# Decoder trunk: the output projection of the attention heads as seven block products

**Profiler page.** One profiled execution on the slowest core, in us unless ns is written; L12 is line 12 of the kernel. 1 busy time (PEld: TensorE's weight loads), 2 busy tenths in 40 slices (PEclk: granted clock), 3 DMA queues, 4 the chain that ended last, 5 costly groups with the idle time before them and its releaser, 6 DMA issues. The chain is left out here.

```text
span 3075.9 us, 40324 instructions
## 1 busy us (share of the span) xinstructions
PE 2955.4 (96%) x14940; PEld 2453.7 (80%) x14940; DVE 2197.4 (71%) x3590; ACT 1478.5 (48%) x2469; POOL 708.6 (23%) x390
## 2 busy tenths in 40 slices
PE   8998889999999999999999989899999999999998
PEld 6797876788877888888877978668888788888877
DVE  7778887343469999988548688763443899998783
ACT  6378766433353333344325787663343533334442
POOL 1121036221221222201222200652213222222021
PEclk9999999999999999999999999999999999999999
DMA  7555730432342222264355477104416222224542
GB/s 235 172 145 141 156 101 18 136 130 76 77 94 83 82 83 83 82 223 140 113 136 145 112 181 157 45 27 154 138 41 137 55 83 83 83 85 151 168 131 75
DMA packets 314050, 350.32 MB, mean 114 GB/s; under 512 B 21872, under 2 KB 244592, under 8 KB 313344
## 3 DMA queue, kind: packets, MB, share of 16 engines
q1 hardware_dynamic: 298912, 314.20, 35.3%
q0 software_dynamic: 6656, 16.78, 2.9%
q10 hardware_dynamic: 8288, 16.78, 1.7%
HBM read 270.04 MB, written 111.21 MB: 124 GB/s over the span
## 5 line engine op out<-in xcount | busy, mean ns | idle before, releaser
L1033 POOL TENSOR_TENSOR w_lo<-raw,w_hi 128x1024 fp32r<-128x1024 f32 (+4 forms) x124 | 268.0, 2167 | 831.1 <-ACT w_hi L1123 829.5
L2438 PE MATMUL ps<-xs_hi,w_hi 128*128 128x512 f32 (+2 forms) x1328 | 412.0, 391 | 12.6 <-ACT relu_b L1338 6.2
L2438 PE MATMUL ps<-xs_lo,w_hi 128*128 128x512 f32 (+2 forms) x1328 | 410.4, 390 | 0.0
L2438 PE MATMUL ps<-xs_hi,w_lo 128*128 128x512 f32 (+2 forms) x1328 | 409.8, 390 | 0.0
L2438 PEld LDWEIGHTS ps<-xs_hi,w_hi 128*128 128x128 f32 (+2 forms) x1328 | 246.1, 187 | 71.6 <-ACT relu_b L1338 7.6
L2438 PEld LDWEIGHTS ps<-xs_lo,w_hi 128*128 128x128 f32 (+2 forms) x1328 | 248.3, 187 | 54.1
L2438 PEld LDWEIGHTS ps<-xs_hi,w_lo 128*128 128x128 f32 (+2 forms) x1328 | 248.3, 187 | 54.2
L1077 POOL TENSOR_SCALAR p_a<-p_a,rca 128x1024 f32<-128x1024 f32 (+7 forms) x96 | 179.0, 1874 | 402.8 <-DVE rca L2062 402.6
L2728 PE MATMUL ps<-xs_hi,w_hi 128*128 128x512 f32 x672 | 262.7, 391 | 7.8 <-DVE w_lo L2282 4.4
L2729 PE MATMUL ps<-xs_lo,w_hi 128*128 128x512 f32 x672 | 262.2, 390 | 0.0
L2730 PE MATMUL ps<-xs_hi,w_lo 128*128 128x512 f32 x672 | 262.1, 390 | 0.0
(11 more groups left out here) (380 smaller groups left out, 6866.8 us busy)
## 6 DMA issues: line engine op xcount, KB each, us to landing
raw<-in_w_gu SPq DMA_DIRECT2D x48, 512.0 KB, 4.6
act_spill<-cv SPq DMA_DIRECT2D x44, 512.0 KB, 5.9
raw<-in_w_in SPq DMA_DIRECT2D x32, 512.0 KB, 5.8
qk_spill<-t_hi SPq DMA_DIRECT2D x24, 512.0 KB, 3.4
qk_spill<-t_lo SPq DMA_DIRECT2D x24, 512.0 KB, 3.6
k_b<-qk_spill SPq DMA_DIRECT2D x32, 384.0 KB
gate_e<-in_w_gu SPq DMA_DIRECT2D x20, 512.0 KB, 4.0
up_e<-in_w_gu SPq DMA_DIRECT2D x20, 512.0 KB, 5.3
```

Source lines behind the costliest of these rows:

```text
L1033: nc.gpsimd.tensor_tensor(w_lo[s][:, w], raw[s][:, w], w_hi[s][:, w].bitcast(f32), ALU.subtract).then_inc(lo_done, 1)
L2438: ins = M(dst[0:c, a:b], w[s][:, k * c:(k + 1) * c], xt[:, a:b], start=(at == 0 and w is w_hi and part == 0), stop=(at == kc - 1 and w is ...
```

**Timings so far.**

| | us |
|---|---|
| median of 3 runs | 3081.16 (3080.09 to 3081.71) |
| the profiled execution | 3077.7 |
| its span in the profile | 3075.9 |
| TensorE matmul (PE) busy | 2955.4, 96% |
| TensorE weight load (PEld) busy | 2453.7, 80% |
| VectorE (DVE) busy | 2197.4, 71% |
| ScalarE (ACT) busy | 1478.5, 48% |
| GpSimd (POOL) busy | 708.6, 23% |

**Task.**

```python
def reference(x, mem, positions, ...):
    h = x
    for l in range(DEPTH):                      # DEPTH = 2
        xn = _rms_norm(h, mix_norm_g[l])
        proj = xn @ w_in[l]
        ...
        mixed = jnp.concatenate([out_a.reshape(b, s, -1), out_b.reshape(b, s, -1)], axis=-1)
        h = h + mixed @ w_out[l]                # (1024 x 1024) @ (1024 x 1024)
        h = h + _memory_attention(_rms_norm(h, mem_attn_norm_g[l]), _rms_norm(mem, mem_norm_g[l]),
                                  w_q_mem[l], w_kv_mem[l], w_o_mem[l])
        h = h + _conv_glu(_rms_norm(h, ffn_norm_g[l]), w_gate_up[l], conv_w[l], conv_b[l], w_down[l])
    return _rms_norm(h, final_norm_g)
```

**Change tried.** The output projection becomes seven products of 512 x 512 weight blocks with 512 x 512 blocks of `mixed`, by the tables of the down projection. Each product has 4 steps of 12 matmuls: 28 steps, 336 matmuls for each layer. Five further details:

- Of the seven weight blocks, four are sums of two blocks formed in DRAM beforehand (`rows_o`, `cols_o`: copies issued from SyncE's queue beside the projection units `rb` to `qb`, additions issued by GpSimd behind the `vb` units). Two are plain blocks. The last is a difference, which GpSimd forms in `raw` from a second load.
- A load is now 512 KB for two steps, 14 loads for each layer in place of 8, and 2 second loads.
- The sums of blocks of `mixed` are formed by GpSimd (products 2, 3, 6) and VectorE (4, 5), then split by ScalarE and VectorE. On each engine the order within a step is fixed: weights before the operand, sums before low parts.
- The results are added into `out_acc` (two quadrants) and `xs_raw` (the two others), loaded from `h_spill`; the quadrants in `xs_raw` are complete after product 3, are stored to `h_spill`, split over the last eight steps, and read back into `h_t` later.
- The first query unit takes its 16 half chunks in two groups, the early quadrants and then the late ones; the squares for the norm move behind the first query units.

```diff
-    u += [("out", m, KC, P) for m in range(KC)]
+    u += [("out", m, KC, P) for m in range(2 * NPR)]
...
+KO = KC // 2
+DIFFERENCE_AT = {4 * NPR - 5: 2 * NPR - 2, 4 * NPR - 3: 2 * NPR - 1}
+SQUARES_AT = {0: [2, 3, 4], 1: [5, 6, 7]}
+NO = NPR * KO
+OUT_AT = [n if n < NO - KO else 2 * n - (NO - KO) for n in range(NO)]
+QUERY_AT = [NO - KO + 1 + 2 * i if i < KO else NO + i for i in range(2 * KC)]
+BY_POOL = (2, 3, 6)
+OUT_POOL = [n for n in range(2 * KO, NO) if n // KO in BY_POOL]
+OUT_DVE = [n for n in range(2 * KO, NO) if n // KO not in BY_POOL]
+EARLY = [(k, int(k < KO)) for k in range(KC)]
+LATE = [(k, int(k >= KO)) for k in (0, 1, 4, 5, 2, 3, 6, 7)]
+COPY_AT = {("rb", 1): 0, ("qb", 0): 1, ("qb", 1): 2, ("qb", 2): 3}
+ADD_AT = {("vb", (0, 0)): 0, ("vb", (0, 1)): 1, ("vb", (1, 0)): 2, ("vb", (1, 1)): 3}
...
-    j += [("unit", U_AT["out", m]) for m in range(KC)]
+    j += [("O", p, i) for p in range(NPR) for i in range(2)]
...
-MEMORY = [("qm", 0), ("ssqc", 1), ("qm", 1), ("qm", 2), ("SM", 0), ("qm", 3), ("qm", 4), ("SM", 1), ("qm", 5), ("qm", 6), ("qm", 7)]
+MEMORY = [("qm", 0), ("qm", 1), ("qm", 2), ("ssqc", 1), ("SM", 0), ("qm", 3), ("qm", 4), ("SM", 1), ("qm", 5), ("qm", 6), ("qm", 7)]
...
+        out_acc = at("out_acc", [P, 2, KO, HALF], f32, AB)
...
+        def out_block(part, n):
+
+            return (xs_hi, xs_lo, xs_raw)[part][:, KO + n % KO, HALF:T]
+
+        def mixed_block(b, j):
+
+            a = HALF * (b[2] == "2")
+            return mixed[:, KO * (b[1] == "2") + j, a:a + HALF]
+
+        def out_source(n):
+
+            p, j = divmod(n, KO)
+            return mixed_block(DN_PRODUCTS[p][0], j) if p < 2 else out_block(2, n)
...
+            def copy_out_weights(m):
+
+                l, r, c = now["layer"], slice(P * m, P * m + P), slice(2 * P * m, 2 * P * m + 2 * P)
+                sp.dma_start(rows_o[l, r, :], w_out[l, r, :]).then_inc(pre_copy, 16)
+                sp.dma_start(cols_o[l, c, :], w_out[l, c, 0:HALF]).then_inc(pre_copy, 16)
+
+            def load_out_weights(u, s):
+
+                l, (p, jj) = now["layer"], divmod(u, 2)
+                r0, r1 = slice(2 * P * jj, 2 * P * jj + 2 * P), slice(P * KO + 2 * P * jj, P * KO + 2 * P * jj + 2 * P)
+                left, right = slice(0, HALF), slice(HALF, D)
+                src = (rows_o[l, r0, left], rows_o[l, r0, right], w_out[l, r0, left], w_out[l, r1, right],
+                       cols_o[l, r0, :], cols_o[l, r1, :], w_out[l, r0, left])[p]
+                if u == 0:
+                    after_out(sp, pre_sum, 16 * 2 * KO)
+                sp.dma_start(raw[s][:, :].rearrange("p (k c) -> p k c", c=HALF), src.rearrange("(k p) c -> p k c", p=P)).then_inc(w_dma[s], 16)
+                if p == NPR - 1:
+                    wait_full(sp, ("VA", 0))
+                    sp.dma_start(out_second(u), w_out[l, r1, right].rearrange("(k p) c -> p k c", p=P)).then_inc(d2_dma[u % 2], 16)
...
+            def sum_out_weights(m):
+
+                l, r, c = now["layer"], slice(P * m, P * m + P), slice(2 * P * m, 2 * P * m + 2 * P)
+                if m == 0:
+                    after_out(pool, pre_copy, 16 * 2 * KO)
+                pool.dma_start(rows_o[l, r, :], w_out[l, P * (KO + m):P * (KO + m + 1), :], accum_op=ALU.add, max_dma_last_dim=4096).then_inc(pre_sum, 16)
+                pool.dma_start(cols_o[l, c, :], w_out[l, c, HALF:D], accum_op=ALU.add, max_dma_last_dim=4096).then_inc(pre_sum, 16)
+
+            def out_sum(n):
+
+                if n not in OUT_POOL:
+                    return
+                (b0, b1, sign), j = DN_PRODUCTS[n // KO], n % KO
+                wait_out(pool, n - KO)
+                nc.gpsimd.tensor_tensor(out_block(2, n), mixed_block(b0, j), mixed_block(b1, j),
+                                        ALU.add if sign > 0 else ALU.subtract).then_inc(sum_pool, 1)
+
+            def out_weights_lo(g, m):
+
+                s, w = g % 2, slice(HALF * (m % 2), HALF * (m % 2) + HALF)
+                pool.wait_ge(hi_done, splits(g, m % 2))
+                nc.gpsimd.tensor_tensor(w_lo[s][:, w], raw[s][:, w], w_hi[s][:, w].bitcast(f32), ALU.subtract).then_inc(lo_done, 1)
+
+            def out_difference(g, u):
+
+                s = g % 2
+                pool.wait_ge(w_dma[s], 16 * (g // 2 + 1))
+                after_out(pool, d2_dma[u % 2], 16)
+                block = raw[s][:, :].rearrange("p (k c) -> p k c", c=HALF)
+                nc.gpsimd.tensor_tensor(block, block, out_second(u), ALU.subtract).then_inc(ddiff_done, 1)
...
+                    kind, i = UNITS[n % U][0:2]
+                    if kind == "out" and i >= 2:
+                        for m in (2 * i, 2 * i + 1):
+                            if m in DIFFERENCE_AT:
+                                u = DIFFERENCE_AT[m]
+                                out_difference(l * U + U_AT["out", u], u)
+                            out_sum(m)
+                            out_weights_lo(l * U + n, m)
+                    else:
+                        split_lo(l * U + n)
+                    if (kind, i) in ADD_AT:
+                        sum_out_weights(ADD_AT[kind, i])
...
+                def out_hi(n):
+
+                    if n >= NO:
+                        return
+                    if n // KO == 1:
+                        wait_out(act, n - KO)
+                    elif n in OUT_POOL:
+                        after_out(act, sum_pool, OUT_POOL.index(n) + 1)
+                    else:
+                        after_out(act, dsum_done, OUT_DVE.index(n) + 1)
+                    A(out_block(0, n), out_source(n), ACT.Copy).then_inc(xhi_done, 1)
+
+                def out_weights_hi(m):
+
+                    u, part = divmod(m, 2)
+                    g = l * U + U_AT["out", u]
+                    s, w = g % 2, slice(HALF * part, HALF * part + HALF)
+                    act.wait_ge(w_dma[s], 16 * (g // 2 + 1))
+                    if u >= 2 * NPR - 2:
+                        after_out(act, ddiff_done, u - (2 * NPR - 2) + 1)
+                    wait_out(act, m - 4)
+                    A(w_hi[s][:, w], raw[s][:, w], ACT.Copy).then_inc(hi_done, 1)
+
+                def early_high(b):
+
+                    after(act, back_dma[1], 16 * (3 + b[0] // KO))
+                    A(half_of(xs_hi, b), half_of(xs_raw, b), ACT.Copy, scale=packs[:, l, G_MQ + b[0]:G_MQ + b[0] + 1]).then_inc(xhi_done, 1)
+
                 wait_drained(act, ("VA", 0))
-                for k in OUT_ORDER[3:]:
-                    A(xs_hi[:, k, :], mixed[:, k, :], ACT.Copy).then_inc(xhi_done, 1)
+                wait_drained(act, ("SA", 0, 1, 3))
+                wait_full(act, a_transposes(*units[-1])[-1])
+                early = [(slice(0, KO), slice(HALF, T)), (slice(KO, KC), slice(0, HALF))]
+                late = [(slice(0, KO), slice(0, HALF)), (slice(KO, KC), slice(HALF, T))]
                 split_hi(U_AT["out", 1])
-                for n, k in enumerate(OUT_ORDER):
-                    after(act, xlo_done, KC + n + 1)
-                    after(act, back_dma[n % 2], 16 * (n // 2))
-                    act.dma_start(h_t[:, k, :], h_spill[k, :, :]).then_inc(back_dma[n % 2], 16)
+                for i, (ks, t) in enumerate(late):
+                    act.dma_start(out_acc[:, i, :, :], h_spill[ks, :, t].rearrange("k p t -> p k t")).then_inc(back_dma[0], 16)
+
+                def memory_high(i):
+
+                    after(act, kv_in[i], 16)
+                    for k in (0, 4):
+                        A((km_hi, vm_hi)[i][:, k:k + 4, :], kv_raw[:, i, k:k + 4, :], ACT.Copy).then_inc(kvhi_done, 1)
+
+                for n in range(NO):
+                    if n < NO - KO:
+                        out_weights_hi(n + KO)
+                    elif n == NO - 2:
+                        split_hi(U_AT["qm", 0])
+                    out_hi(n + KO)
+                    if n in (2, 4):
+                        ks, t = early[n // 2 - 1]
+                        act.dma_start(xs_raw[:, ks, t], h_spill[ks, :, t].rearrange("k p t -> p k t")).then_inc(back_dma[1], 16)
+                    if n in (5, 13):
+                        i = n // 8
+                        after(act, kv_out[0], 16 * KC)
+                        after(act, kv_out[1], 16 * KC)
+                        act.dma_start(kv_raw[:, i, :, :], kv_spill[KC * i:KC * (i + 1), :, :].rearrange("f p c -> p f c")).then_inc(kv_in[i], 16)
+                    if n == 12:
+                        memory_high(0)
+                    if n in (17, 21):
+                        i = n // 4 - 4
+                        for part in range(2):
+                            wait_drained(act, ("O", 2 + i, part))
+                        ks, t = early[i]
+                        act.dma_start(h_spill[ks, :, t].rearrange("k p t -> p k t"), xs_raw[:, ks, t]).then_inc(back_dma[1], 16)
+                    if n >= NO - KC:
+                        early_high(EARLY[n - (NO - KC)])
+                after_out(act, sum_pool, len(OUT_POOL))
```

(178 more changed lines are left out.)

48 lines of the change are left out of this document (35 added, 13 removed).

**Effect.** The edit cost 0.69% of the run time.

| | before | changed |
|---|---|---|
| median, us | 3080.62 (3074.68 to 3081.71, 4 runs) | 3101.19 (3097.54 to 3102.55, 4 runs) |
| ratio of the times | | 1.0069, 95% interval 1.0057 to 1.0082 |
| span of the profiled execution, us | 3075.9 | 3099.8 |
| mean granted clock | 0.991 | 0.986 |

The changed kernel is 0.69% slower, some 21 us.

A forecast was written before the change was run, and what follows sets the result against it. TensorE was taken as the bound in the output projection. The terms -21.8 + 7 + 2.5 + 1.5 - 2 summed to -12.8 us, so 3068.4 us, range 3057 to 3086.

The forecast's parts named there:

- 96 matmuls less are worth 21.8 us: Output projection: 48 of 384 matmuls dropped in each layer, all on TensorE's path, at 0.227 us each: 21.8 us saved.
- The old waits for a low weight part: Output projection: TensorE's existing waits, 1.8 us in the first layer, would go, saving about 2 us.
- GpSimd would be pressed: Products 2, 3 and 6: low part and block sum take GpSimd 3.2 us a step, against 2.7 us for a step.
- a chain of loads, difference, sum and low part would hold the last product: Towards product 6: loads about 6 us, difference about 3 us, then sum and low part; 1 to 6 us for each layer.
- 7 us of stalls for both layers: Towards product 6: stalls of 1 to 6 us for each layer, entered in the sum as some 7 us in all.
- VectorE stays under its limit: Output projection: VectorE has 20 additions of 1.22 us in some 76 us, so it was given no stall.
- The terms for DMA: Weight loads and DRAM traffic: 2.5 us for loads behind 1024 KB transfers, 1.5 us for copies and sums of weights.
- weight loads behind large transfers: Output projection: weight loads queue behind 1024 KB transfers that take 7.5 us to land; 2 to 3 us in all.
- copies and sums in DRAM: Attention: copies and sums of weights in DRAM, where DMA share is already 0.94, may cost 1 to 2 us.
- The way to slower that was named: Output projection: ring with GpSimd runs at 3.2 us over all 28 steps, gives back 28 us, ends at 3090; slower 0.14.

**Why the prediction was wrong.**

It forecast 3068.4 us, in a range of 3057 to 3086; measured were 3101.19. **The main cause: making the block sums on the fly, those of the activations and the one difference of the weights, holds TensorE up by more than the seven products save.** With both left out, and the weight sums in DRAM too (the bare form from here on), the kernel took 3056.11 us, ratio 0.9928 to the kernel before; with them 1.0069. The preparation costs 43 us for the two layers, the seven products save 22.

**That 96 matmuls less are worth 21.8 us: right.** They were said to lie all on the path at 0.227 us each. The bare form shows it: 22 us below the kernel before, TensorE at 40.00 of 40 us in the stage, and 88.1 us for the stage with its first query unit against 100.3 before. The old waits for a low weight part, 1.8 us in the first layer and 1.0 in the second, put at about 2 us, went too.

**That GpSimd would be pressed and that a chain of loads, difference, sum and low part would hold the last product: right in kind.** The chain can be read on GpSimd's timeline of the changed kernel:

```profile
646.25 1.28 POOL L1164 TENSOR_TENSOR xs_raw<-mixed 128x512 f32<-128x512 f32 x1
647.50 1.28 POOL L1171 TENSOR_TENSOR w_lo<-raw,w_hi 128x512 fp32r<-128x512 f32 x1
651.39 2.36 POOL L1179 TENSOR_TENSOR raw<-raw,y_fin 128x1024 f32<-128x1024 f32 x1 [2.61 <-DMA y_fin<-in_w_out]
653.71 1.26 POOL L1164 TENSOR_TENSOR xs_raw<-mixed 128x512 f32<-128x512 f32 x1
```

The low part that ends at 646.3 us frees the ring slot, both loads are issued then, the second lands at 651.4, the difference takes 2.36 us, the sum queued behind it 1.26 us, then come the sum's high and low part on ScalarE and VectorE, and TensorE, which had waited 4.43 us, starts at 656.9: 10.6 us from freed slot to matmul, for a unit that lasts 5.4 us.

**Its size was the first term that failed: 7 us of stalls for both layers, where leaving the difference alone out won 16 us** (3083.79 us, ratio 1.0017). The chain had all its links in the forecast, the operand sum behind the difference too; what was too small is the time that it costs. TensorE waited 0.82 and 4.43 us for it in the first layer and 1.86 and 4.51 us in the second, 11.6 us in all, of which 1.6 us are left without the difference. Behind the two long waits the matmuls came at the slower clock, which the forecast did not have: 8 in 3.45 us and 13 in 5.66 us, where 0.227 us each would make 1.8 and 3.0, so some 4 us more. That makes 14 of the 16 us. The operand sum in this chain is not what made it long: with GpSimd's sums left out and the difference kept, 10.8 us pass from freed slot to matmul, and TensorE waits 5.04 us.

**The larger miss is the step "VectorE stays under its limit".** Of 29 us that the activation sums cost (3069.84 us without them, ratio 0.9975), GpSimd's twelve for each layer account for 12 us (3086.59 us without those alone); the other 17 belong to VectorE's eight, or to the two together. VectorE was judged by its 20 additions of results, 24 us of 76; its sums and low parts were put at nothing. With them it was busy for 63.0 us of the 100 from 568 to 668 us, which is still under the limit on average, but from 620 to 640 us, while it made its sums, for 16.5 of 20 us (8.60 in the first ten, 7.91 in the second; 4.6 went to two low parts of the memory keys), and the rest it spent on waits of 0.70 us for ScalarE's high parts: there it was full. A sum, the wait for ScalarE's high part and the low part follow one another on it in order, and ScalarE stood 43.2 us of the first layer's stage waiting for sums, with the high parts of later weights behind it. On VectorE's timeline:

```profile
632.34 0.68 DVE L2270 SCALAR_TENSOR_TENSOR xs_raw<-mixed 128x512 f32<-128x512 f32 x1
633.71 0.69 DVE L2280 TENSOR_TENSOR xs_lo<-xs_raw,xs_hi 128x512 fp32r<-128x512 f32 x1 [0.70 <-ACT xs_hi L1569]
634.32 1.77 DVE L2270 SCALAR_TENSOR_TENSOR xs_raw<-mixed 128x512 f32<-128x512 f32 x1
636.79 0.69 DVE L2280 TENSOR_TENSOR xs_lo<-xs_raw,xs_hi 128x512 fp32r<-128x512 f32 x1 [0.69 <-ACT xs_hi L1569]
```

and on GpSimd's at the same time:

```profile
634.28 1.27 POOL L1171 TENSOR_TENSOR w_lo<-raw,w_hi 128x512 fp32r<-128x512 f32 x1 [5.20 <-ACT w_hi L1580]
```

From low part to low part 3.08 us pass, of a step of 2.7 us, before any addition of results (2 x 1.2 us) comes in between. The same sum takes 0.68 us when GpSimd is idle and 1.77 us beside GpSimd's low part of 634.28 to 635.55 us: it ends 0.54 us after that one. The Trainium skill, page "SBUF — State Buffer", section "SBUF: two separate sides", says that VectorE with two SBUF inputs and GpSimd take an exclusive lock on a shared port pair for a whole instruction, whichever starts first; by that rule the VectorE instruction does its 0.68 us behind GpSimd's, and the trace agrees within 0.14 us. No run measured what this contention costs the kernel.

**The clock was missing from the sum.** The waits of the first layer's stage and query unit are 15.4 us. Behind three of them TensorE took 11.4 us for 26 matmuls, most of them 0.427 us apart, where 26 x 0.227 = 5.9 us would do, which loses 5.5 us more. Together 20.9 of the 23.0 us by which the stage (111.1 us) exceeds that of the bare form (88.1 us); some 2 us are not assigned. The granted clock was 0.51 of full speed from 635 to 640 us and 1.00 from 640.5 to 646 us. The Trainium skill, page "TensorE: Matmul & The Clock Gate", Part 1, has 1.2 and 2.4 GHz as the two states of TensorE's clock gate; the trace agrees, by these two levels.

**The terms for DMA are not borne out.** 2.5 us were put down for weight loads behind large transfers, and 1.5 us for copies and sums in DRAM. Without the DRAM traffic the ratio was 1.0067 for 1.0069, a difference within the noise, though one of 1.5 us would be so too. In the bare form the weights kept up at a DMA share of 0.77.

**The way to slower that was named, GpSimd at 3.2 us a step over all 28 steps and 3090 us in the end, is not what happened either.** GpSimd's pair of sum and low part took some 3.0 us a step in the third and fourth product, near the estimate, but without its sums the kernel is still slower than before (ratio 1.0030). Several chains limit in turn: moving two low parts of the memory keys, 2.3 us each, away from VectorE's crowded steps cut a wait of 3.49 us to 1.28 us, and won nothing that could be measured (3097.66 us, ratio 1.0071), as TensorE then waited 1.8 us longer for the weights at the end of the sixth product and longer in the first query unit.

What stays open: how the 17 us divide between VectorE's order, its contention with GpSimd and what the two engines' sums cost only together. VectorE's sums were not left out alone, which would have told the last of these.

**What to carry to other kernels.**

- When a change shortens the work of a saturated TensorE, price the preparation of its operands not by each engine's busy share but by the chain of one step across the engines, with the waits that in-order engines pass on to later work. Here VectorE and GpSimd, each busy for 63% of the 100 us around the stage, stalled an engine that needed a step every 2.7 us.
- A wait taken away in one place moves to the next chain; leave out all suspected costs together once, for what the form itself is worth (22 us here), then each alone.
- Sums of weight blocks made ahead in DRAM cost nothing that could be measured; the one difference made on chip in the ring of weight slots cost 16 us.

**What the runs showed of the hardware.**

Short waits of TensorE can cost more than their length: behind idle times of 2.46, 3.49 and 4.43 us in the first layer's stage the matmuls came every 0.43 us for some 3 to 5 us. The length of the wait alone does not decide it: in the run without the weight difference one of 1.82 us, which ended at 668.8 us, was followed by matmuls at 0.43 us from 670.4 us on, and in the run with the two low parts moved one of 2.63 us was not. Which rule the clock follows there was not tried.
